# An encoder block on eight cores: the mix transposed by DMA, wider weight staging and a list order with other durations

### What is the reference?

```python
proj = x @ w_in                                  # 1024 -> q 512 | k 128 | v 128 | u 512 | v_g 512
attn = banded_window_attention(q, k, v, sink)    # 8 heads, |t-s| <= 128, softmax with a sink logit
sgu = gelu(u) * (w_s @ layer_norm(gelu(v_g)) + b_s)   # in chunks of 128 positions, 8 groups
mixed = concat(rms_norm(attn), rms_norm(sgu))    # 1024 wide
x = layer_norm(alpha * x + mixed @ w_out)
h = square(relu(x @ w_ff1))                      # 1024 -> 4096
x = layer_norm(alpha * x + h @ w_ff2)            # 4096 -> 1024
```

### What was edited?

From block 8 on, `mix_t` transposes the two halves by two DMA transposes, issued on SyncE, into one of two `mixT` buffers; blocks 0 to 7 keep TensorE's transposes, with the copy on ScalarE. W_ff1 and W_out are staged through six buffers (two in `x1T`, four in the room of the last two quarters of W_ff1), and their casts are spread over ScalarE, VectorE and GpSimd. The copies of q of the first seven blocks and the squares of the first two `ff1` go to ScalarE. Where ScalarE's next operation needs another activation table, a one-element activation is put ahead of it, at the place where the engine came free. The scheduler's durations are changed, `ff2` tracks its two halves of rows apart (`x1rh`), and the last `ff1` are recorded after the loop. The core of the diff:

```diff
 PE_LAT = 180.0
-HOP = 80.0
+HOP = 140.0
 TBL = 1283.0
+TINY = 190.0
 DMA_FIX = 2000.0
 DMA_RATE = {"sp": 250.0, "pool": 150.0, "act": 250.0}
 
 def _d_pe(cols):
-    return sum((c / 2.4 + 2.5) if c >= 128 else 31.0 for c in cols)
+    return sum((c / 2.4 + (4.0 if c > 256 else 5.5)) if c >= 128 else 31.0 for c in cols)
 
 def _d_dve(n, mode):
     return n / mode / 0.96 + 155.0
 
 def _d_act(n):
-    return 230.0 + 0.833 * n
+    return 180.0 + 0.85 * n
...
-            if e == "act" and o.tbl is not None:
+            if e == "act" and o.tbl is not None and o.tbl != tblstate[0]:
+
+                w = Op()
+                w.eng, w.fn, w.is_dma, w.signal, w.ticket, w.sem, w.semval = "act", self.warm[o.tbl], False, False, None, None, None
+                w.dur, w.tbl, w.lat, w.idx, w.tag, w.v, w.nbytes = TINY, o.tbl, 0.0, o.idx, o.tag, o.v, 0
+                w.alldeps = {self.warm_dep}
+                self.warm_dep = w
+                w.users = []
+                w.st = efree[e]
+                w.fin = efree[e] + TBL + TINY
+                streams[e].append(w)
                 tblstate[0] = o.tbl
...
-    mixT = A.buf("mixT", BF16, [8, 128])
+    A.off = (A.off + 7) // 8 * 8
+    NMT = 2
+    NPE = 8
+    mixT_all = [A.alloc(BF16, [8, 128]) for i in range(1)]
+    mixT = [[Buf(mixT_all[0][:, 4 * k:4 * k + 4, :], f"mixT0_{k}") for k in range(2)]]
+    A.cover([b_.lt for b_ in mixT[0]])
+    for i in range(1, NMT):
+        ap = A.alloc(BF16, [8, 128])
+        mixT_all.append(ap)
+        mixT.append([Buf(ap[:, 4 * k:4 * k + 4, :], f"mixT{i}_{k}") for k in range(2)])
+        A.cover([b_.lt for b_ in mixT[i]])
...
+    x1rh = [[Buf(x_.ap[:, s_, :], f"x1rh{i}_{s_}") for s_ in range(2)] for i, x_ in enumerate(x1r)]
...
+    wscr = small("wscr", 2)
+    R.warm_dep = R.dve(lambda e: e.memset(wscr.ap, 0.0), [], [wscr], 1)
+    R.warm = {t: (lambda e, f=f: e.activation(out=wscr.ap[:, 1:2], in_=wscr.ap[:, 0:1], func=f)) for t, f in (("el", AF.Exp), ("gelu", AF.Gelu))}
...
+    s67 = [[Buf(w1q[q].ap.rearrange("p c n -> p (c n)")[:, h * 2048:(h + 1) * 2048].bitcast(F32), f"st{q}{h}") for h in range(2)] for q in (6, 7)]
+    slots = w1st[1:] + s67[1] + s67[0]
+    fresh = [False] * 6
+
+    def slot_extra(j):
+
+        if j >= 2 and not fresh[j]:
+            fresh[j] = True
+            return [w1q[7 if j < 4 else 6]]
+        return []
+
+    def cast(k, rd, wr, out, src):
+        if k % 4 == 1:
+            R.dve(lambda e: e.tensor_copy(out=out, in_=src), rd, wr, 1024, 2)
+        elif k % 4 == 3:
+            R.pool(lambda e: e.tensor_copy(out=out, in_=src), rd, wr, 512)
+        else:
+            R.act(lambda e: e.activation(out=out, in_=src, func=AF.Copy), rd, wr, 1024)
 
     def load_w1():
 
         k = wp[0]
         wp[0] += 1
         q, r = divmod(k, 4)
-        sg = w1st[k % NX1]
+        j = (k + 4) % 6 if k < 24 else (k % 4 if k < 28 else k % 2)
+        sg = slots[j]
         flat = w1q[q].ap.rearrange("p c n -> p (c n)")
         sl = slice(r * 1024, (r + 1) * 1024)
-        R.dma("sp", lambda e: e.dma_start(out=sg.ap, in_=w_ff1[q][:, sl]), [], [sg], f"w1st{k % NX1}", 524288)
-        rd, wr = ([sg], [w1p[k], w1q[q]]) if r == 0 else ([sg, w1q[q]], [w1p[k]])
-        if k % 3 == 2:
-            R.pool(lambda e: e.tensor_copy(out=flat[:, sl], in_=sg.ap), rd, wr, 512)
-        else:
-            R.dve(lambda e: e.tensor_copy(out=flat[:, sl], in_=sg.ap), rd, wr, 1024, 2)
+        R.dma("sp", lambda e: e.dma_start(out=sg.ap, in_=w_ff1[q][:, sl]), [], [sg] + slot_extra(j), f"w1st{j}", 600000)
+        rd, wr = ([sg], [w1p[k], w1q[q]] + (s67[q - 6] if q >= 6 else [])) if r == 0 else ([sg, w1q[q]], [w1p[k]])
+        cast(k, rd, wr, flat[:, sl], sg.ap)
...
-    wost = w1st + [ybuf[0]]
...
-        st = wost[c % 4]
+        st = slots[c % 4]
         R.dma("sp", lambda e, c=c, st=st: e.dma_start(out=st.ap, in_=w_out[c * 128:(c + 1) * 128, :]),
-              [], [st], f"stage{c % 4}", 524288)
-        R.dve(lambda e, c=c, st=st: e.tensor_scalar(out=w_out_bf[c].ap, in0=st.ap, scalar1=gcol.ap[:, c:c + 1],
-                                                    scalar2=None, op0=ALU.mult), [st, gcol], [w_out_bf[c]], 1024, 2)
+              [], [st] + slot_extra(c % 4), f"w1st{c % 4}", 600000)
+        if c % 2 == 0:
+            R.act(lambda e, c=c, st=st: e.activation(out=w_out_bf[c].ap, in_=st.ap, func=AF.Copy, scale=gcol.ap[:, c:c + 1]),
+                  [st, gcol], [w_out_bf[c]], 1024)
+        else:
+            R.dve(lambda e, c=c, st=st: e.tensor_scalar(out=w_out_bf[c].ap, in0=st.ap, scalar1=gcol.ap[:, c:c + 1],
+                                                        scalar2=None, op0=ALU.mult), [st, gcol], [w_out_bf[c]], 1024, 2)
...
-        R.dve(lambda e: e.tensor_copy(out=dst.ap, in_=pq.ap), [pq], [dst, gate[b]], 512)
+        if b < 7:
+            R.act(lambda e: e.activation(out=dst.ap, in_=pq.ap, func=AF.Copy), [pq], [dst, gate[b]], 512)
+        else:
+            R.dve(lambda e: e.tensor_copy(out=dst.ap, in_=pq.ap), [pq], [dst, gate[b]], 512)
...
+    def mix_t(m):
+        R.tag = f"mixt{m}"
+        R.at(m + 1 + V_MT, 0.1, 2)
+        if m < NPE:
+            sg, an = sgu_n[m % NSG], attn_n[m % 2]
+            R.pe(lambda e: [e.transpose(psT.ap[:, c, :], (an.ap[:, c * 128:(c + 1) * 128] if c < 4 else
+                                                          sg.ap[:, (c - 4) * 128:(c - 3) * 128]), ident.ap) for c in range(8)],
+                 [an, sg, ident], [psT], [128] * 8)
+            R.act(lambda e: e.activation(out=mixT_all[m % NMT], in_=psT.ap, func=AF.Copy), [psT], mixT[m % NMT], 760)
+            return
+        for k, src in enumerate((attn_n[m % 2], sgu_n[m % NSG])):
+            dst = mixT[m % NMT][k]
+            R.dma("sp", lambda e, src=src, dst=dst: e.dma_start_transpose(out=dst.ap, in_=src.ap), [src], [dst],
+                  f"mixT{m % NMT}_{k}", 327680)
 
     def mix(m):
         R.tag = f"mix{m}"
-        R.at(m + 1 + V_MIX, 0.5, 18)
+        R.at(m + 1 + V_MIX, 0.5, 16)
         p = m % 2
         yb = ybuf[m % 3]
         R.dma("sp", lambda e: e.dma_start(out=yb.ap, in_=x[m * 128:(m + 1) * 128, :]), [], [yb], f"yl{m % 3}", 524288)
-        sg, an = sgu_n[m % NSG], attn_n[p]
-        R.pe(lambda e: [e.transpose(psT.ap[:, c, :], (an.ap[:, c * 128:(c + 1) * 128] if c < 4 else
-                                                      sg.ap[:, (c - 4) * 128:(c - 3) * 128]), ident.ap) for c in range(8)],
-             [an, sg, ident], [psT], [128] * 8)
-        R.dve(lambda e: e.tensor_copy(out=mixT.ap, in_=psT.ap), [psT], [mixT], 1024, 2)
+        mt, mta = mixT[m % NMT], mixT_all[m % NMT]
         for hf in range(2):
             pp = nextq()
-            R.pe(lambda e, hf=hf, pp=pp: [e.matmul(pp.ap, lhsT=mixT.ap[:, c, :], rhs=w_out_bf[c].ap[:, hf * 512:(hf + 1) * 512],
+            R.pe(lambda e, hf=hf, pp=pp: [e.matmul(pp.ap, lhsT=mta[:, c, :], rhs=w_out_bf[c].ap[:, hf * 512:(hf + 1) * 512],
                                                    start=(c == 0), stop=(c == 7)) for c in range(8)],
-                 [mixT] + w_out_bf, [pp], [512] * 8)
+                 mt + w_out_bf, [pp], [512] * 8)
...
-                if k == 0:
+                if k == 0 and i > 1:
...
+            mix_t(b - 1)
+        while fn < NI - NHXT and 2 * fn + 3 + lag(fn) <= b:
```

More of the change, by code:

```diff
@@ L180, in schedule @@
                             pick = rh[0]
-                            st = efree[e] + TBL
+                            st = efree[e] + TBL + TINY
                         else:
@@ L191, in schedule @@
                     if e == "act" and o.tbl is not None and o.tbl != tblstate[0]:
-                        st = max(t, efree[e] + TBL)
+                        st = max(t, efree[e] + TBL + TINY)
                     cand = (st, -rank[o], i, o, None)
@@ L641, in build_nc @@
                   [tmpA, tmpB], [biasT], 384)
-    V_FRONT, V_SGU, V_ATT, V_MIX, V_FFX, V_FF = 0.0, 0.41, 0.75, 1.69, 5.2, 5.9
+    V_FRONT, V_SGU, V_ATT, V_MT, V_MIX, V_FFX, V_FF = 0.0, 0.41, 0.75, 1.3, 1.95, 5.2, 5.9
     small_dma("m_gc", gcol, gcol.ap, mix_g)
@@ L668, in rsqrt @@
     def rsqrt(src_ap, src_buf, eps, outb):
-        R.pool(lambda e: e.tensor_scalar(out=outb.ap, in0=src_ap, scalar1=eps, scalar2=None, op0=ALU.add), [src_buf], [outb], 50)
-        R.pool(lambda e: e.tensor_tensor(out=outb.ap, in0=outb.ap, in1=mhalf.ap, op=ALU.pow), [outb, mhalf], [outb], 50)
+        R.pool(lambda e: e.tensor_scalar(out=outb.ap, in0=src_ap, scalar1=eps, scalar2=None, op0=ALU.add), [src_buf], [outb], 90)
+        R.pool(lambda e: e.tensor_tensor(out=outb.ap, in0=outb.ap, in1=mhalf.ap, op=ALU.pow), [outb, mhalf], [outb], 290)
     def front(b):
@@ L711, in sgu @@
         R.dve(lambda e: e.tensor_scalar(out=vn[p].ap, in0=g.ap, scalar1=mv[p].ap[:, 0:1], scalar2=rstd[p].ap,
-                                        op0=ALU.subtract, op1=ALU.mult), [g, mv[p], rstd[p]], [vn[p]], 512, 2)
```

(41 more changed lines are left out.)

### What does the profiler show before the change?

One profiled execution on the slowest core, in us unless ns is written; L12 is line 12 of the kernel. 1 busy time (PEld: TensorE's weight loads), 2 busy tenths in 40 slices (PEclk: granted clock), 3 DMA queues, 4 the chain that ended last, 5 costly groups with the idle time before them and its releaser, 6 DMA issues.

```text
span 2745.7 us, 55945 instructions; the slowest of 8 cores (2726.5 to 2745.7 us)
## 1 busy us (share of the span) xinstructions
PE 2628.2 (96%) x20122; PEld 1684.9 (61%) x20332; DVE 1391.5 (51%) x2562; ACT 1091.1 (40%) x1853; POOL 662.8 (24%) x941
## 2 busy tenths in 40 slices
PE   4679999999999999999999999999999999999998
PEld 2347776776777677677777777864444444444443
DVE  5776667677667767767667673112122221122213
ACT  3345555655656565565656654520001100011000
POOL 1331212212112211211111111113234332344323
PEclk8789999999999999999999999999999999999987
DMA  8764434433433443343443336873445334354332
GB/s 257 223 158 120 110 103 112 117 97 109 124 109 101 112 117 105 105 120 103 116 116 96 116 102 150 180 192 123 141 166 177 130 129 163 138 184 146 132 107 77
DMA packets 181474, 362.53 MB, mean 132 GB/s; under 512 B 79696, under 2 KB 79696, under 8 KB 172112
## 3 DMA queue, kind: packets, MB, share of 16 engines
q1 hardware_dynamic: 141488, 224.97, 25.1%
q10 hardware_dynamic: 16528, 91.76, 9.9%
q0 software_dynamic: 23184, 42.22, 9.5%
HBM read 216.54 MB, written 150.99 MB: 134 GB/s over the span
## 4 chain that ended last, share of the span: by engine, by line
PE 90%; issue 2%; DVE 2%; DMA 2%; ACT 2%; POOL 1%; SPq 0%; DVEq 0%; POOLq 0%; ACTq 0%
PE psum L867 32%; PE psum L829 30%; PE psum L782 8%; PE psum L681 4%; PE psum L695 4%; PE psum L697 4%; PE psum L738 2%; PE psum L751 2%; PE psum L906 1%; DMA arena<-w_gu 1%; PE psum L776 1%; PE psum L687 1%; PE psum L689 1%; DMA arena<-w_ff 1%; PE psum L713 1%
## 5 line engine op out<-in xcount | busy, mean ns | idle before, releaser
L829 PE MATMUL psum<-arena 128*128 128x256 bf16 x8192 | 983.6, 273 | 4.1 <-ACT arena L833 1.5
L867 PE MATMUL psum<-arena 128*128 128x512 bf16 x3888 | 878.1, 384 | 5.7 <-DVE arena L874 0.9
L829 PEld LDWEIGHTS psum<-arena 128*128 128x128 bf16 x8192 | 771.3, 98 | 141.7 <-issue 42.4
L867 PEld LDWEIGHTS psum<-arena 128*128 128x128 bf16 x3968 | 390.0, 99 | 493.0 <-issue 58.1
L833 ACT ACTIVATE arena<-psum 128x512 f32<-128x512 f32 x512 | 302.9, 593 | 296.5 <-PE psum L829 287.7
L669 POOL TENSOR_SCALAR arena<-arena 128x1 f32<-128x1 f32 x320 | 78.1, 244 | 1405.2 <-DVE arena L880 462.5
L884 ACT ACTIVATE arena<-arena 128x1024 f32<-128x1024 f32 x62 | 77.0, 1241 | 814.3 <-DVE arena L882 441.4
L874 DVE SCALAR_TENSOR_TENSOR arena<-psum,arena 128x512 f32<-128x512 f32 x124 | 85.8, 692 | 614.3 <-PE psum L867 544.0
L747 ACT ACTIVATE arena<-arena 128x512 bf16<-128x512 f32 x380 | 231.6, 626 | 202.0 <-DVE arena L744 166.3
L744 DVE SCALAR_TENSOR_TENSOR arena<-psum,arena 128x512 f32<-128x512 f32 x380 | 249.1, 678 | 7.8 <-PE psum L738 7.1
L782 PE MATMUL psum<-arena 128*128 128x512 bf16 x960 | 226.5, 388 | 14.1 <-DVE arena L779 6.8
(11 more groups left out here) (84 smaller groups left out, 2030.0 us busy)
## 6 DMA issues: line engine op xcount, KB each, us to landing
hsc<-arena SPq DMA_DIRECT2D x256, 256.0 KB, 2.3
arena<-hsc ACTq DMA_DIRECT2D x58, 1024.0 KB, 5.2
arena<-x SPq DMA_DIRECT2D x64, 512.0 KB, 4.8
x1s<-arena SPq DMA_DIRECT2D x64, 512.0 KB, 2.7
out<-arena SPq DMA_DIRECT2D x31, 1024.0 KB, 4.8
arena<-x1s ACTq DMA_DIRECT2D x29, 1024.0 KB, 5.4
arena<-xt POOLq DMA_DIRECT2D x64, 256.0 KB, 5.0
arena<-w_ff SPq DMA_DIRECT2D x32, 512.0 KB, 5.5
```

Source lines behind the costliest of these rows:

```text
L829: R.pe(lambda e, fc=fc, ph=ph, z=z: [e.matmul(ph.ap[:, z * 256:(z + 1) * 256], lhsT=w1q[fc // 4].ap[:, c, (fc % 4) * 128:(fc % 4 + 1) * 12 ...
L867: R.pe(lambda e, s_=s_, q=q: [e.matmul(ps[s_][hf].ap, lhsT=hb[fc // 16].ap[:, fc % 16, s_ * 128:(s_ + 1) * 128], rhs=w2c[fc // 4].ap[:, fc ...
```

### What were the times without the change?

| | |
|---|---|
| time, three executions | 2736.93, 2870.37 (median), 3171.15 us |
| profiled execution | 2747.33 us, its span 2745.7 us on the slowest core |
| spans of the eight cores | 2726.5 to 2745.7 us |
| TensorE busy (PE) | 2628.2 us, 96% of the span |
| VectorE busy (DVE) | 1391.5 us, 51% |
| ScalarE busy (ACT) | 1091.1 us, 40% |
| GpSimd busy (POOL) | 662.8 us, 24% |
| share of the chain that ended last | PE 90%, issue, DVE, DMA and ACT 2% each |
| DMA moved | 362.53 MB, mean 132 GB/s |
| DMA transposes of x1h | 64, median 3.4 us from issue to landing |

### Faster or slower?

Faster: a run takes 2.7% less time than it did.

The changed kernel takes 0.9733 of the time before, 95% interval [0.9711, 0.9756]: 2662.5 us against 2736.9 us, 73 us less by the ratio.

What follows compares the result with a forecast made beforehand. TensorE was taken to bound the kernel where matmuls are dense, with VectorE busiest in the first 175 us. Terms 37 + 20 + 3 = 60 us off 2736.9 us gave 2677 us, range 2640 to 2722 us.

Steps and rivals of the forecast that it cites:

- The transposes: Dense part: 448 TensorE transposes of 76 ns replaced by hidden DMA transposes, 34 us, with the waits about 37 us saved.
- the in-order queue of SyncE: Dense part: a waiting transpose exposes 3.4 us in each of 56 blocks, 190 us back; slower by over 2%: 0.05.
- The start: First 200 us: VectorE, busiest engine there, loses 22 us of casts and copies; 20 us counted as saved.
- Table loads and order: No place named: table loads and durations only shift what already has slack, 3 us saved.

### Why was the prediction right, and where its reasons were not?

The time came out inside the range, some 14 us under the predicted 2677 us. Of the three terms one was right in kind and nearly in size, one was right in size for a mostly wrong reason, which is luck, and one was missed.

**Main cause, as measured.** The gain is TensorE's transposes removed, on top of early table loads: the one-element activations let ScalarE load its next table while it is idle, so that the load no longer stands between TensorE and its next matmul. Going from the kernel before to the changed one by kernels that were run: the kernel before with early table loads alone took 18 us less (0.9933 of before); the changed kernel with all transposes on TensorE, which adds the new start, recording and durations, is at 0.9842, another 25 us; with the DMA transposes it is at 0.9733, the last 30 us. The slowest core, which sets these times, scatters by some 10 us from one execution to the next; the median span of the eight cores scatters by 5 us at most and gives 15, 30 and 23 us for the same three steps. The early loads weigh more than these 18 us say: with them left out of the changed kernel it took 2712 us, so that 48 of the 73 us are lost, and with the transposes back on TensorE as well nothing was left (1.0023 of before).

**The transposes (predicted 37 us, measured 30).** Said: in the dense part TensorE is the limit, so 448 transposes of 76 ns are 34 us, plus 3 us of their waits, and the DMA transposes that replace them are hidden. That held, with a somewhat smaller size. The kernel with the transposes back on TensorE took 2692.5 us against 2662.5 (23 us by the median core). The DMA transposes land after 4.0 us in the median, and TensorE waited for them for 2.2 us in all. The rival, the in-order queue of SyncE holding up what lies behind, would have added 190 us and didn't occur.

**The start (predicted 20 us, measured about 22 as the sum of two parts).** Said: VectorE is the busiest engine in the first 175 us, so 22 us of its work moved elsewhere shorten the start by most of that. The size was near by luck, the reason mostly wrong. With those casts and copies back on the engines of before the kernel lost only 7 us, which isn't clear of noise. With the three old staging buffers it lost 15 us: these buffers lie where ff1's input goes, so ff1 can't start until the staging is over; its first matmul came at 176 us in place of 132 us. Both put back together wasn't run. The rows behind the prediction also cover only two stretches between 75 and 150 us; before 50 us VectorE was busy for 10 to 12 of each 25 us. A high busy share of an engine in a stretch named the wrong limit; the sign to follow was that in the kernel before ff1 also began only at 172 us, when the last cast of W_ff1 had started at 163.9.

**Table loads and order (predicted 3 us, measured 18 to 48).** Said: "table loads and durations only shift what already has slack". This is the step that failed: the table loads were put at next to nothing, as work in slack. For the durations it was true: with the old ones the changed kernel took 2665.0 us, the same. For the table loads it was not. The trace of before showed TensorE waiting for only 14 us in its dense part, so there seemed to be little to win. But that figure belonged to the old order. In the new one, ScalarE's loads of 1.28 us stand behind the wait for their input, twice in each block, and the chain matmul, load, Gelu, statistics, load, Exp, Relu, matmul leaves TensorE for 9 us in the block looked at; without early loads TensorE waits for 42 us in the dense part in place of 6, and the kernel takes 48 us more.

**Why the parts add up to more than the whole.** Undone one at a time, the early loads (48), transposes (30), staging (15) and casts (7, within noise) make 100 us, and the whole is 73. About 30 us of the early loads only repair what the changed order would lose: the changed kernel with all transposes on TensorE and no early loads had TensorE waiting 38 us for ScalarE in its dense part, the kernel before 1.5 us. Which piece of the change makes the table loads wait longer stays open. It isn't the durations (with the old ones and no early loads they waited 154 us between 300 and 1600 us, and the kernel took 2710.7 us); the new priorities of the transposes and of the mix (the mix is ordered a quarter of a block later than before, by a value of 1.95 in place of 1.69 that the diff shown leaves out) and the last ff1 recorded after the loop weren't tried apart. The rows tracked by halves in ff2 gave nothing visible: that part took 908 us before and after.

### What carries over to other kernels?

In these kernels a table load in front of an activation ran only after that activation's wait (92 of 100 loads looked at stood idle first, 146 us in all), so its 1.28 us lie in the path whenever ScalarE is ready before its input; a one-element activation of the same function, put where ScalarE comes free, moves the load into idle time. When such loads seem harmless because the engine is late, count them again after every change of order. Where TensorE is the limit and the DMA engines are half idle, transposes by DMA can give most of their TensorE time back: here 30 us of 34 (23 by the median core), with 2.2 us of waiting for them.

### What was not expected of the hardware?

A DMA transpose of 128x512 bf16 from SBUF to SBUF landed after 4.0 us in the median, hardly another time than the 3.4 us of one of 128x1024 from DRAM in the same run, with twice the elements. A load of an activation table took 1283 ns in the mean of the 102 that lie between 300 and 1600 us, and in the loads looked at the activation followed 0.01 to 0.02 us after its end.
